# A decoder layer on 8 cores: the order of every engine's queue computed at build time, first pieces cast on chip, k and v buffers by piece

### What is the reference?

```python
D_MODEL = 1024; SEQ = 4096; WINDOW = BLOCK = CHUNK = 128; D_FF = 4096
def token_mixer(x, ...):
    h = jnp.einsum('bsd,de->bse', x, w_in) + b_in
    q, k, v, z, gate_a, gate_g = jnp.split(h, offs, axis=-1)
    y_a = sliding_window_attention(q, k, v, sinks) @ w_br_a
    y_g = chunked_spatial_gating(jax.nn.gelu(z), g_ln_g, g_ln_b, g_w_s, g_b_s) @ w_br_g
    mix = jax.nn.sigmoid(gate_a) * y_a + jax.nn.sigmoid(gate_g) * y_g
    return mix @ w_out
def reference(x, ...):
    mixed = token_mixer(x, ...)
    x = layer_norm(DEEPNORM_ALPHA * x + mixed, ln1_g, ln1_b)
    x = layer_norm(DEEPNORM_ALPHA * x + squared_relu_mlp(x, w_up, w_down), ln2_g, ln2_b)
```

### What does the change do?

`schedule` runs over the finished program before semaphores are assigned. Every operation carries an estimated duration. Repeatedly, the operation that could start earliest among the first few left of each queue (10 for TensorE, 8 for ScalarE, 12 for VectorE, 6 for GpSimd, 3 for SyncE) is put next on its engine, with 0.06 us added for each place that it would jump; all loads share one modelled wire, and loads on GpSimd's queue keep their order. Dependences are unchanged by it.

Beside that, the first four pieces of x and of the first weight come through SyncE's queue in float32 into `reg1` and are cast by VectorE and ScalarE; the second weight's pieces wait for the second cast. The bias `bzv` is loaded right behind them. k is 24 buffers and v ten instead of one each, and the copies of a half of k go to one engine. The bf16 copy of the first norm's output is an operation named later (`o_K`) than before.

```diff
@@ -46,6 +46,8 @@
         self.signal = False
         self.ev_sem = None
         self.ev_val = None
+        self.cost = 0.2
+        self.table = None
 
 ENGS = ("pe", "act", "dve", "pool", "sp")
 
@@ -88,8 +90,59 @@
         for nb in new_bufs:
             nb.readers = nb.readers + acc
 
+    def schedule(self):
+
+        look = {"pe": 10, "act": 8, "dve": 12, "pool": 6, "sp": 3}
+        seen_after = {"pe": 0.3, "act": 0.2, "dve": 0.15, "pool": 0.2, "sp": 0.2}
+        left = {e: list(self.ops[e]) for e in ENGS}
+        order = {e: [] for e in ENGS}
+        free = {e: 0.0 for e in ENGS}
+        done = {}
+        wire = 0.0
+        table = None
+        while True:
+            best = None
+            for e in ENGS:
+                held = False
+                for pos, o in enumerate(left[e][:look[e]]):
+                    if o.dma and held and e == "pool":
+                        continue
+                    held = held or o.dma
+                    at = free[e]
+                    for d in o.deps:
+                        t = done.get(d)
+                        if t is None:
+                            at = None
+                            break
+                        at = max(at, t if d.dma else t if d.eng == e else t + seen_after[d.eng])
+                    if at is None:
+                        continue
+                    if o.table is not None and o.table != table:
+                        at += 1.3
+                    key = (at + 0.06 * pos, pos)
+                    if best is None or key < best[0]:
+                        best = (key, at, e, pos, o)
+            if best is None:
+                break
+            _, at, e, pos, o = best
+            del left[e][pos]
+            order[e].append(o)
+            if o.table is not None:
+                table = o.table
+            if o.dma:
+                free[e] = at + (0.9 * o.ndma if e == "pool" else 0.45)
+                wire = max(wire, at + 1.0) + o.cost
+                done[o] = max(wire, at + 2.2)
+            else:
+                free[e] = at + o.cost
+                done[o] = free[e]
+        assert not any(left.values())
+        self.ops = order
+        return max(done.values())
+
     def build(self, final_waits=()):
         nc = self.nc
+        self.schedule()
         for e in ENGS:
             for o in self.ops[e]:
                 keep = set()
@@ -310,26 +363,43 @@
...
+        def timed(o, cost, table=None):
+            o.cost = cost
+            o.table = table
+            return o
+
+        def width(ap):
+            n = 1
+            for d_ in ap.shape[1:]:
+                n *= d_
+            return n
+
+        def dve_cost(ap):
+            return 0.17 + width(ap) / 940.0
+
...
         def act(out, in_, func, R, W, bias=0.0, scale=1.0):
-            return P.op("act", lambda e: e.activation(out=out, in_=in_, func=func, bias=bias, scale=scale), reads=R, writes=W)
+            tab = "gelu" if func == AF.Gelu_apprx_tanh else "exp" if func == AF.Exp else None
+            return timed(P.op("act", lambda e: e.activation(out=out, in_=in_, func=func, bias=bias, scale=scale), reads=R, writes=W),
+                         0.28 + width(out) / 1120.0, tab)
 
...
-            o = P.op("sp", lambda e: e.dma_start(out=dst, in_=src), writes=W, dma=True)
+            o = timed(P.op("sp", lambda e: e.dma_start(out=dst, in_=src), writes=W, dma=True), width(dst) / 600.0)
             o.deps.update(after)
             return o
 
@@ -341,7 +411,7 @@
...
-            return P.op("pe", f, reads=R, writes=W)
+            return timed(P.op("pe", f, reads=R, writes=W), 8 * 0.216 * width(out) / 512)
...
@@ -380,8 +450,8 @@
...
-                P.op("pool", (lambda loader, s: lambda e: loader(e, ring[s]))(loader, s), writes=[new], dma=True, ndma=ndma,
-                     chan=ring_chan[s])
+                timed(P.op("pool", (lambda loader, s: lambda e: loader(e, ring[s]))(loader, s), writes=[new], dma=True, ndma=ndma,
+                           chan=ring_chan[s]), 6.7)
...
@@ -424,19 +493,31 @@
...
+        stage = [(reg1[:, i * 1024:(i + 1) * 1024], Buf("stage%d" % i)) for i in range(8)]
+        for kp in range(4):
+            k0, k1 = 2 * kp, 2 * kp + 2
+            for i, src in ((0, xT_v[:, k0:k1, 128:640]), (1, w_in_v[:, k0:k1, 2560:3072])):
+                sg_, bsg = stage[2 * kp + i]
+                ld(sg_.rearrange("p (k n) -> p k n", k=2), src, [bsg])
+        ld(bcol[:], bcol_d[:, :], [C["bcol"]])
+        ld(bzv, bzv_d[:, :], [B_bzv])
+        casts = []
+        for kp in range(4):
+            k0, k1 = 2 * kp, 2 * kp + 2
+            casts.append(cp(xT[:, k0:k1, 128:640], stage[2 * kp][0].rearrange("p (k n) -> p k n", k=2), [stage[2 * kp][1]], [B_x[0][kp]]))
+            act(ring[0][:, k0 * 512:k1 * 512], stage[2 * kp + 1][0], AF.Copy, [stage[2 * kp + 1][1]], [B_ring[0][kp]])
+
         def first_x(th, kp):
             lo, k0, k1 = 128 + th * 512, 2 * kp, 2 * kp + 2
-            P.op("pool", lambda e: e.dma_start(out=xT[:, k0:k1, lo:lo + 512], in_=xT_v[:, k0:k1, lo:lo + 512]),
-                 writes=[B_x[th][kp]], dma=True)
+            timed(P.op("pool", lambda e: e.dma_start(out=xT[:, k0:k1, lo:lo + 512], in_=xT_v[:, k0:k1, lo:lo + 512]),
+                       writes=[B_x[th][kp]], dma=True), 1.65)
 
         def first_w(s, kp):
             k0, k1 = 2 * kp, 2 * kp + 2
-            P.op("pool", lambda e: e.dma_start(out=ring[s][:, k0 * 512:k1 * 512].rearrange("p (k n) -> p k n", k=2),
-                                               in_=w_in_v[:, k0:k1, 2560 + s * 512:3072 + s * 512]),
-                 writes=[B_ring[s][kp]], dma=True)
-        for kp in range(4):
-            first_x(0, kp)
-            first_w(0, kp)
+            o = P.op("pool", lambda e: e.dma_start(out=ring[s][:, k0 * 512:k1 * 512].rearrange("p (k n) -> p k n", k=2),
+                                                   in_=w_in_v[:, k0:k1, 2560 + s * 512:3072 + s * 512]),
+                     writes=[B_ring[s][kp]], dma=True)
+            timed(o, 1.65).deps.add(casts[1])
         for kp in range(4):
             first_w(1, kp)
         for kp in range(4):
@@ -511,7 +592,10 @@
...
-            if prev is not None:
+            if prev is None:
+                for b in range(NB):
+                    Prog.alias_after([B_vln[b]] + B_uT[b], [b_ for _, b_ in stage])
+            else:
...
@@ -630,25 +713,29 @@
...
-            B_kd = Buf("kd")
-            B_V = Buf("V")
-            Prog.alias_after([B_kd, B_V], [B_bzv])
+            B_kd = [[Buf("kd") for _ in range(6)] for _ in range(4)]
+            B_V = [Buf("V") for _ in range(NB + 2)]
+            B_kv = [b_ for row in B_kd for b_ in row] + B_V
...
             wkv, bkv = w8((g, "kv", 0))
             for c_ in range(2):
-                for part, t0, n in (("h", 0, 128), (0, 128, 512), (1, 640, 512)):
...
                     for half in range(2):
                         hk = 2 * c_ + half
                         pr = slice(half * 64, half * 64 + 64)
                         po = slice(64 - half * 64, 128 - half * 64)
-                        act(kdT[pr, hk, t0:t0 + n], ps[pr, b, 0:n], AF.Identity, [B_ps[b], C["bcol"]], [B_kd], bias=bcol[pr, 48 + hk:49 + hk])
-                        ts(kdT[po, hk, t0:t0 + n], ps[pr, b, 0:n], bcol[pr, 48 + hk:49 + hk], ALU.add, [B_ps[b], C["bcol"]], [B_kd])
+                        for i, pd in enumerate((pr, po)):
+                            if half == 0:
+                                act(kdT[pd, hk, t0:t0 + n], ps[pr, b, 0:n], AF.Identity, [B_ps[b], C["bcol"]], [B_kd[hk][ip + 3 * i]], bias=bcol[pr, 48 + hk:49 + hk])
+                            else:
+                                ts(kdT[pd, hk, t0:t0 + n], ps[pr, b, 0:n], bcol[pr, 48 + hk:49 + hk], ALU.add, [B_ps[b], C["bcol"]], [B_kd[hk][ip + 3 * i]])
                 if c_ == 0:
                     for e_ in (4, 5):
...
-            P.op("pool", lambda e: e.memset(Vaug[:, :, :, 64:65], 1.0), writes=[B_V])
+            P.op("pool", lambda e: e.memset(Vaug[:, :, :, 64:65], 1.0), writes=[B_V[NB + 1]])
             for b0 in (0, 1, 3, 5, 7):
                 if b0 in (1, 5):
...
@@ -663,10 +750,10 @@
...
+                   [B_ps[b], C["brow"]], B_V[b0:b0 + nb_])
             release((g, "kv", 0))
 
 
@@ -754,15 +841,16 @@
...
-                P.op("pe", f, reads=[B_q[2 * hk][th], B_q[2 * hk + 1][th], B_kd], writes=[B_ps[0], B_ps[1]])
+                P.op("pe", f, reads=[B_q[2 * hk][th], B_q[2 * hk + 1][th]] + B_kd[hk], writes=[B_ps[0], B_ps[1]]).cost = 0.5
...
@@ -805,7 +893,7 @@
...
-                P.op("pe", f, reads=c["bpts"] + [B_V], writes=[B_ps[4]])
+                timed(P.op("pe", f, reads=c["bpts"] + [B_V[blk], B_V[blk + 1], B_V[NB + 1]], writes=[B_ps[4]]), 0.25)
...
@@ -909,6 +997,8 @@
...
                 r1, br1, s = oc[blk]
                 ln_affine(r1, br1, s, x1[:, blk, :], [B_x1[blk]])
+
+            def o_K(blk):
```

(77 more changed lines are left out.)

### What does the profiler show before the change?

One profiled execution on the slowest core, in us unless ns is written; L12 is line 12 of the kernel. 1 busy time (PEld: TensorE's weight loads), 2 busy tenths in 40 slices (PEclk: granted clock), 3 DMA queues, 4 the chain that ended last, 5 costly groups with the idle time before them and its releaser, 6 DMA issues.

```text
span 1124.2 us, 16913 instructions; the slowest of 8 cores (1121.3 to 1124.2 us)
## 1 busy us (share of the span) xinstructions
PE 1032.8 (92%) x5894; PEld 503.6 (45%) x6002; DVE 617.9 (55%) x1084; ACT 354.3 (32%) x476; POOL 145.6 (13%) x170
## 2 busy tenths in 40 slices
PE   6986999999988999999999879999998989999996
PEld 2344455554434444444444544555543434444442
DVE  0876366764756421344787645677556653123377
ACT  0332476651132410231013227666313142003200
POOL 5220002000122000101223000200011111010012
PEclk9998999999999999999999989999998989999999
DMA  9996309441677870883169930572446368139012
GB/s 140 172 182 80 38 1 114 58 57 57 129 113 118 148 103 1 121 129 51 78 151 141 118 38 1 63 90 39 94 74 114 57 113 126 25 47 163 16 57 94
DMA packets 90515, 98.65 MB, mean 88 GB/s; under 512 B 4672, under 2 KB 76992, under 8 KB 89920
## 3 DMA queue, kind: packets, MB, share of 16 engines
q0 software_dynamic: 83520, 73.93, 48.8%
q1 hardware_dynamic: 6912, 23.63, 6.1%
HBM read 163.09 MB, written 8.39 MB: 153 GB/s over the span
## 4 chain that ended last, share of the span: by engine, by line
PE 69%; DVE 15%; issue 8%; ACT 5%; DMA 2%; DVEq 1%; POOL 0%; ACTq 0%; POOLq 0%; SPq 0%
PE ps L342 43%; PE ps L1006 19%; DVE scr L317 4%; ACT scr L326 3%; DVE scr L762 3%; PE ps L556 2%; DVE reg L317 2%; DVE lst L491 2%; PE ps L788 1%; DVE regK L322 1%; PE ps L663 1%; ACT regK L326 1%; PE ps L754 1%; DMA ring<-w_in 1%; PE ps L806 1%
## 5 line engine op out<-in xcount | busy, mean ns | idle before, releaser
L342 PE MATMUL ps<-reg,ring 128*128 128x512 bf16 x1494 | 345.2, 382 | 4.6 <-ACT reg L326 1.8
L342 PE MATMUL ps<-xT_s,ring 128*128 128x512 bf16 (+1 forms) x1085 | 253.6, 379 | 5.2 <-DVE regK L322 2.5
L342 PEld LDWEIGHTS ps<-reg,ring 128*128 128x128 bf16 x1536 | 148.3, 99 | 182.7 <-issue 15.1
L1006 PE MATMUL ps<-ring,reg 128*128 128x512 bf16 x1004 | 220.6, 379 | 1.1
L326 ACT ACTIVATE scr<-ps 128x512 f32<-128x512 f32 (+1 forms) x192 | 139.8, 736 | 240.0 <-PE ps L342 227.7
L342 PEld LDWEIGHTS ps<-xT_s,ring 128*128 128x128 bf16 x1120 | 104.2, 99 | 124.6 <-issue 16.8
L317 DVE SCALAR_TENSOR_TENSOR reg<-ps,scr 128x512 bf16<-128x512 f32 x128 | 87.4, 691 | 124.3 <-ACT scr L326 124.0
L1006 PEld LDWEIGHTS ps<-ring,reg 128*128 128x128 bf16 x1024 | 100.2, 98 | 120.8
L495 POOL TENSOR_TENSOR lst<-lst,mhalf 128x1 f32<-128x1 f32 x48 | 57.8, 1203 | 359.1 <-DVE lst L322 353.7
L762 DVE CUSTOM_DVE_ANT_1 scr<-ps,masks 128x1024 f32<-128x1024 f32 x64 | 78.0, 1219 | 35.6 <-PE ps L754 22.6
L326 ACT ACTIVATE scr<-scr,amx 128x1024 bf16<-128x1024 f32 x64 | 73.5, 1148 | 70.7 <-DVE amx L317 69.5
(11 more groups left out here) (67 smaller groups left out, 690.2 us busy)
## 6 DMA issues: line engine op xcount, KB each, us to landing
ring<-w_up POOLq DMA_DIRECT2D x16, 1024.0 KB, 12.3
ring<-w_down POOLq DMA_DIRECT2D x16, 1024.0 KB, 16.5
ring<-w_in POOLq DMA_DIRECT2D x12, 1024.0 KB, 30.2
ring<-w_in POOLq DMA_DIRECT2D x16, 512.0 KB, 11.8
regK<-x SPq DMA_DIRECT2D x16, 512.0 KB, 5.9
y<-scr SPq DMA_DIRECT2D x15, 512.0 KB, 2.7
ring<-w_brg POOLq DMA_DIRECT2D x8, 512.0 KB, 15.7
lnbuf<-lnrep SPq DMA_DIRECT2D x4, 1024.0 KB, 11.3
```

The source lines that it names most:

```text
L342: r = e.matmul(out, lhsT=a, rhs=b, start=(k == 0), stop=(k == 7))
L1006: r = e.matmul(ps[:, b2 + half, :], lhsT=hreg[fi // 8][:, th, fi % 8, bb * 128:(bb + 1) * 128], rhs=wd[quarter][:, fi % 4, half * 512:(hal ...
```

### How fast was the old version?

| what | value |
|---|---|
| time, median of 3 | 1126.18 us |
| profiled execution, its own time / span of its slowest core | 1125.77 / 1124.2 us |
| TensorE busy | 1032.8 us (92%) |
| VectorE, ScalarE, GpSimd busy | 617.9, 354.3, 145.6 us |
| granted TensorE clock, mean of that core | 0.98 |
| first matmul starts / last matmul ends | 8.58 / about 1113.9 us |
| weight loads into the ring, median from issue to landing | 11.8 to 30.2 us |

### What did the forecast say?

TensorE was taken to set the time, busy 1032.8 of 1124.2 us. Gains of 13 (layer norm), 10 (k and v), 5 (attention), 5 (start) and 4 (clock) sum to 37: 1126 - 37 = 1089 us, range 1068 to 1114.

### Did it help?

The edit saved 5.3% of the run time.

The changed kernel takes 1066.31 us (median of 4), the kernel before 1125.82 us: a ratio of 0.9471, 95% interval 0.945 to 0.9493, or 59.5 us less. One of the four runs of each was slow (1255.84 and 1280.58 us) and is left out of the ratio, though not of the medians. The profiled execution took 1065.34 us, its slowest core 1063.8 us. TensorE is busy 1023.1 us (96%) there, 9.7 us less than before, though it does the same matmuls; its idle time fell from 91.4 to 40.7 us.

The account below looks back on a forecast made before the run.

Parts of the forecast that it names:

- The layer norm gaps: Transposes behind the first layer norm wait 19.6 us in 7 gaps; TensorE running other ready matmuls gives 13 us back.
- The prediction's other reason: Behind the first layer norm: the cast of the block is now a separate step, part of the 13 us.
- 4 us for the clock: Gaps also cost clock, 0.94 granted from 33 to 100 us; fewer gaps would give perhaps 4 us.
- Attention: First group's stretch holds 13.2 us idle, its twin alike; units already mixed, estimated durations can misplace some; 5 us.
- k and v: Value and spatial matmuls wait 8.4, 4.3 and 2.1 us for VectorE; a buffer per piece and reordering give 10 us.
- The start: First 64 matmuls end at 30.5 us; float32 loads through SyncE, cast on chip, bring last pieces some 5 us sooner.
- The way to the other side: Wrong modelled durations put engines before unready work; gaps grow 30 us, about 1155 us; slower by over 2% given 0.06.

### Why was the prediction wrong?

The direction was right, and a gain of over 2% had been given the best chance (0.75); the forecast of 1089 us was 23 us too slow, and the range (1068 to 1114 us) began 2 us above the measured 1066.3. The main cause of the 59.5 us is the order of ScalarE's queue in the output projection stage, which the prediction did not name: with that one queue reordered on the kernel before, and nothing else, the kernel took 1095.8 us, 30.0 us less. Most of the rest lies in attention (16.4 us) and in the gate, k and v stages (10.2 us); in attention TensorE's order and its helpers' are needed together, in the gate, k and v stages the finer buffers or the order of all queues give as much by themselves.

**The layer norm gaps: 13 us forecast, 30.8 us measured in their stage, by another mechanism.** TensorE's transposes behind the first layer norm, in the output projection stages, waited 19.6 us for ScalarE. The step that failed was "other matmuls are ready within ten places of the queue": it took TensorE's own order for the cure, because TensorE did the waiting. With TensorE kept in program order and only the other queues reordered, these stages took the same 110.63 us as with everything reordered, without a gap. What ScalarE did in that stage before, from its timeline:

```profile
302.54 1.06 ACT L326 ACTIVATE scr<-reg 128x1024 bf16<-128x1024 f32 x1 [7.69 <-DVE reg L317]
303.50 0.67 ACT L326 ACTIVATE scr<-ps,hgate 128x512 f32<-128x512 f32 x1
311.86 1.06 ACT L326 ACTIVATE scr<-reg 128x1024 bf16<-128x1024 f32 x1 [7.69 <-DVE reg L317]
312.82 1.01 ACT L326 ACTIVATE reg<-ps 128x1024 bf16<-128x1024 bf16 x1
313.72 0.68 ACT L326 ACTIVATE scr<-ps,hgate 128x512 f32<-128x512 f32 x1
```

From 304.2 to 311.86 us ScalarE stood in front of the bf16 copy of a normalised block that VectorE had not finished. Behind it in the queue, and ready, were the copy of the transposed block and the gate's tanh: the transposes ended at 305.07 us and the gate's matmuls at 306.80, but the copy began at 312.82 and the tanh at 313.72. VectorE then waited for that tanh before it went on to the next block's norm, so each held the other up, and TensorE stood idle for 4.74 us before its next transposes:

```profile
304.46 0.61 PE L925 MATMUL ps<-identb,scr 128*128 128x128 bf16 x8
304.91 1.89 PE L342 MATMUL ps<-xT_s,ring 128*128 128x512 bf16 x8
...
313.26 0.64 PE L925 MATMUL ps<-identb,scr 128*128 128x128 bf16 x8 [4.74 <-ACT scr L326]
...
314.51 0.69 DVE L317 SCALAR_TENSOR_TENSOR scr<-scr,ps 128x512 f32<-128x512 f32 x1 [2.81 <-ACT scr L326]
```

The same stage with ScalarE alone reordered:

```profile
301.19 0.69 ACT L395 ACTIVATE scr<-ps,hgate 128x512 f32<-128x512 f32 x1 [0.47 <-PE ps L412]
303.36 1.02 ACT L395 ACTIVATE reg<-ps 128x1024 bf16<-128x1024 bf16 x1 [1.49 <-PE ps L997]
305.09 0.69 ACT L395 ACTIVATE scr<-ps,hgate 128x512 f32<-128x512 f32 x1 [0.70 <-PE ps L412]
306.14 1.06 ACT L395 ACTIVATE scr<-reg 128x1024 bf16<-128x1024 f32 x1 [0.36 <-DVE reg L384]
```

Tanh and transposed copy go first, and the bf16 copy waits 0.36 us. ScalarE's waits for VectorE in this stage of group 0 (us in total, times, longest), before, and with ScalarE alone reordered:

```profile
ACT scr L326 <- DVE reg L317: 57.1, 8, 10.7
```

```profile
ACT scr L395 <- DVE reg L384: 14.4, 7, 4.2
```

With TensorE alone reordered that wait stayed at 57.0 us and the whole kernel was 9.4 us slower than before. The prediction's other reason, that the cast of the block (this bf16 copy) is now a separate step named later, was half right: with all the edits beside the order, and every queue in program order, these stages became 14.0 us shorter in sum, and ScalarE's wait in the first of them was

```profile
ACT scr L394 <- DVE reg L383: 40.2, 8, 9.0
```

That run had the casts on chip and the finer buffers too, so the 14.0 us are the moved copy's by the argument that the others act elsewhere.

"Perfetto Trace Analysis" of the Trainium skill, section "Sequencer Loop", has the sequencer push an engine's instructions into a queue in which they wait for their semaphores; the trace agrees in what one such wait holds back: 7.69 us with ready work behind it.

A further 8.3 us of these stages' gain is not idle time at all: TensorE was busy 114.17 and 115.40 us there before and 110.63 us twice after. The granted clock was 0.97 and 0.95 of full speed before and 1.00 after, so parts of both stretches had run at the 1.2 GHz level; the 6 us from 312 to 318 us, behind the wait of 4.74 us, show 0.72. The prediction counted 4 us for the clock in all, from the stretch of 33 to 100 us, where the granted clock did not rise (0.94 before, 0.92 after).

**Attention: 5 us forecast, 16.4 us measured.** Here the size was wrong. The prediction read 13.2 us of idle time in the first group from 100 to 260 us, a stretch that also holds 27.5 us of the k and v stage, and counted on 5 us because misjudged durations could misplace some units. TensorE's idle time in the two attention stages themselves fell from 8.9 and 9.3 us to 1.1 and 1.0 us. The fear about the durations did not come true when all queues were ordered by the same durations. It needed TensorE and helpers both: on the kernel before, with TensorE alone reordered, attention took 1.0 us more in sum, with ScalarE alone 0.7 us more, with all but TensorE 5.3 us less, with all queues 16.0 us less. Which helpers it needs was not run.

**k and v: 10 us forecast, 10.2 us measured in those stages, but the agreement is in part luck.** The reason given was that all of k and all of v were one buffer each. In program order the finer buffers took 17.1 us out of them (casts and moved copy were in that run too; group 1, which has no casts, gained 9.2 us of it). But the order alone, with one buffer each, took 14.5 us out, and both together only 10.2 us. Of the order's 14.5 us none came without TensorE: with all other queues reordered these stages took 0.9 us more than before. So here, with the helpers reordered too, TensorE passing over unready work did pay. Added to the order, the finer buffers, the copies of a half of k on one engine and the moved bf16 copy cost 7.5 us (1069.9 against 1062.4 us). In group 0 the order gave some of it back itself. After, VectorE has the spatial gate's weights ready at 67.4 us, but the small matmuls that use them stand behind dense work in TensorE's queue until 77.73 us, and then come in a bunch that VectorE has to follow one by one:

```profile
66.14 1.23 DVE L381 TENSOR_TENSOR wsTb<-reg 128x1024 bf16<-128x1024 f32 x1
...
77.73 0.38 PE L554 MATMUL ps<-wsTb,reg 128*128 128x512 bf16 x1
...
78.44 3.53 DVE L384 SCALAR_TENSOR_TENSOR Cg<-ps,bcol_s,Cg 128x128 f32<-128x128 f32 x8 [10.94 <-PE ps L555]
```

VectorE idles 10.94 us before it; the clock of that stage is 0.91 against 0.94 before, and it takes 77.93 us where program order with the same buffers took 71.33, and 72.49 with TensorE alone in program order, when the first of these matmuls ran at 69.6 us. So it is TensorE's new order that puts them late; whether it does so because the modelled arrival of the constants is too late, no run shows.

**The start: 5 us forecast, 0.3 us measured.** That loads in float32 with casts on chip "should bring the last pieces some 5 us sooner" failed. Before, the last pair of pieces was in use at 21.19 us; after, the last float32 weight piece was cast from 21.98 to 23.04 us, and the first matmul came at 11.46 instead of 8.58 us. In both kernels the 16 DMA engines were near fully busy up to 33 us (a share of 1.01 before, 0.97 after). "Trainium Kernel Development and Optimization" of the Trainium skill, section "Key Constraints", says that loads issued from the SyncE, ScalarE and GpSimd queues share the same 16 DMA engines and that several issuers save only issue time; the trace agrees in that the last piece came 2 us later. From 12.43 us on GpSimd's queue also issued the second weight's pieces; how much they delayed the last pairs was not run. With the old start put back the kernel was 3.6 us slower by the medians (1069.9 us), with intervals that overlap slightly, but not at the start: its first z part ended at 47.80 us, against 47.94. The stage behind it took 81.22 us, against 77.93; why stays open.

**The way to the other side,** in which misjudged durations put engines in front of unready work (1155 us), did not occur for the whole change. With TensorE alone reordered a small form of it did: 1135.2 us, where its dense matmuls waited 26.6 us for ScalarE, against 1.8 us before.

### What carries over to other kernels?

When the busiest engine waits for a helper, read the helper's own queue first: which instruction it stands in front of, and what ready work stands behind. Here one helper's order was worth 30 us, and the waiting engine's order alone cost 9. With all other queues in their new order, though, the waiting engine's order was worth a further 27 us (1089.5 to 1062.4 us), so the two belong together. Parts that remove the same wait do not add, so a change of several parts should be measured part by part: the order alone was at least as fast as the whole.

### What was not expected of the hardware?

Gaps of a few us cost twice: closing 22.5 us of TensorE's idle time in the output projection stages (12.1 and 10.4 us, to zero) shortened the busy time of the same matmuls by another 8.3 us, since the granted clock no longer fell (0.97 and 0.95 to 1.00). The float32 loads on SyncE's queue, which need no cast in flight, had their last piece ready no sooner (23.04 us) than the casting loads on GpSimd's (in use at 21.19 us), with the 16 DMA engines near fully busy in both (a share of 0.97 and 1.01 up to 33 us).
